# The square of the FFN's relu, computed by GpSimd from two relu buffers instead of by ScalarE

## The chip, the cores and the metric

The kernel runs on the 8 cores of one Trainium2 chip. The batch of 16 sequences is split evenly: each core computes two sequences of 2048 tokens by itself, with its own copy of the weights, and no core speaks to another. The metric is the device time in microseconds of the slowest core. Engines are called by the profile's short names: PE is TensorE, PEld its weight load, DVE is VectorE, ACT is ScalarE, POOL is GpSimd and SP is SyncE, which only issues transfers here.

## The reference

The layer is one hybrid decoder block. Each core needs, per token row of width 1024:

```
xn   = rms_norm(x)                                  # ln "x"
proj = xn @ w_in            (1024 x 2840)           # q, k, v, gates, retention inputs
mix  = concat[ nsa_mixer(...), retention_mixer(...) ]
h    = x + mix @ w_out      (1024 x 1024)
hn   = rms_norm(h)                                  # ln "h"
y    = h + square(relu(hn @ w_up)) @ w_down         (1024 x 4096, 4096 x 1024)
```

`nsa_mixer` is attention in three branches (compressed, selected blocks, sliding window) over 8 heads, `retention_mixer` a chunkwise recurrence over 4 heads. The change touches `square(relu(hn @ w_up))` alone: 4096 values for each token.

## The kernel before

**Stages.** The tokens of a core are cut into 8 chunks of 512 (NT = 8, index n). For each chunk there is an input projection, then attention and retention, then the output projection (`wout`) and the second norm. The FFN of chunk n-1 is not done after that chunk, but woven into the attention of chunk n; the FFN of the last chunk stands alone at the end. So there are seven woven stretches (n = 1 to 7) and one bare one. Below, "the first woven stretch" is that of n = 1.

**The FFN.** w_up is cut into 8 pieces `U0` to `U7` of 512 columns, w_down into 8 pieces `D0` to `D7` of 512 rows. A step `("up", n, fc, fs)` gives one 128 x 512 tile of hn @ w_up, transposed (128 FFN columns by 512 tokens): 8 matmuls on PE (L735) into one PSUM bank of a ring of four ("A", shared with the scores of attention). ACT then takes the relu of the bank into an fp32 SBUF tile `relu_t` (L919), waits for itself, and squares it into the bf16 tile `actT[fc % 4][:, fs, :]` (L924). There is one `relu_t` and there are four `actT` tiles. A step `("down", n, p, t, nh)` takes 8 matmuls (L751) over the `actT` tiles of fc = 2p and 2p+1 and adds the result to the residual on DVE (L1164). The chunks' order is: the ups of fc 0 to 3 (16 tiles), the 8 downs of p = 0, the ups of fc 4 and 5, the downs of p = 1, the ups of fc 6 and 7, the downs of p = 2, the downs of p = 3.

**What sets the order.** One generator, `order()`, yields all steps in one fixed sequence, and each engine's program walks through it and emits its part of every step. So each engine's queue has the same order. `merged(n)` weaves the attention steps and the FFN steps by hand-set weights. In attention, a score (PE L594 to L621) is exponentiated by ACT (L871) into one of four `PT` tiles, and the product with the values (PE L640) comes two scores later. DVE then scales and adds the branch (L1063 to L1086). The retention pieces (p = 0 to 8) are strewn between.

**Weights.** `WS` has four slots of 1 MB; the weight pieces go through them in the order of `keys`. The first use of a piece is a POOL transfer from the fp32 input, converted to bf16 (`load`, L1182 to L1197), and a second POOL transfer writes the bf16 piece to a DRAM copy (`keep`, L1202). All later uses are SP transfers from that copy (L1287). The FFN pieces are first used in the first woven stretch. At the step `wfree` of piece i, POOL waits until piece i+2 has landed, issues its `keep`, then waits for PE's last use of piece i and issues the load of piece i+4. From the second woven stretch on, POOL has nothing to do.

Of the kernel before, what the change touches and what calls it, by code (L numbers as in the profile page):

```python
# [7 lines left out]
F32 = mybir.dt.float32  # L8
BF16 = mybir.dt.bfloat16
ALU = mybir.AluOpType  # L10
AF = mybir.ActivationFunctionType
# [4 lines left out]
CH = 512  # L16
# [68 lines left out]
def build(NB=2, NCH=NCH_FULL, consts=None):  # L85
# [27 lines left out]
    pe, act, dve, pool, sp = nc.tensor, nc.scalar, nc.vector, nc.gpsimd, nc.sync  # L113

    with ExitStack() as es:
        def sb(name, shape, dt=F32):
            return es.enter_context(nc.sbuf_tensor("sb_" + name, list(shape), dt))[:]
# [79 lines left out]
        stm = sb("stm", [128, 4], F32)  # L197
        stv = sb("stv", [128, 4], F32)
        actT = [sb(f"actT{i}", [128, 4, CH], BF16) for i in range(4)]
        relu_t = sb("relu_t", [128, CH], F32)  # L200
        WS = [sb(f"WS{i}", [128, 4096], BF16) for i in range(4)]

        bank = [es.enter_context(nc.psum_tensor(f"pb{i}", [128, 512], F32))[:] for i in range(8)]
# [2 lines left out]

        names = ["const_in", "const_sw", "dve_init", "ident_in", "lnw1_in", "x_in0", "x_in1", "x_in2", "x_in3", "xs_in", "x_out0", "x_out1", "x_out2", "x_out3", "cs_in",
                 "pe_ln", "pe_proj", "pe_cmp", "pe_score", "pe_pv", "pe_ret", "pe_wout", "pe_up", "pe_down",
                 "act_ln", "act_proj", "act_cmp", "act_exp", "act_mask", "act_ret", "act_mix", "act_up",
                 "dve_ln", "dve_proj", "dve_cmp", "dve_branch", "dve_topk", "dve_ret", "dve_res",  # L210
                 "ws_in0", "ws_in1", "ws_in2", "ws_in3", "kept_in0", "kept_in1", "kept_in2", "kept_in3",
                 "kept_out0", "kept_out1", "kept_out2", "kept_out3"]
# [4 lines left out]
        def up(name, by=1):  # L217
            count[name] += by
            return sems[name], by

        def at(name):
            return sems[name], count[name]
# [537 lines left out]
        def act_program():  # L760
            slots = 0
            for st in order():
# [71 lines left out]
                elif kind == "kvg":  # L834
                    _, n, t = st
                    kt = (n % NCH) * 4 + t
                    act.wait_ge(*tok["kvg", n, t])
                    act.activation(vs_aug[:, kt, :, 0:64], bank[7][:, 0:128].rearrange("p (g d) -> p g d", g=2), AF.Copy)
                    act.activation(vw_aug[:, kt, :, 0:64], bank[7][:, 128:256].rearrange("p (g d) -> p g d", g=2), AF.Copy)
                    act.activation(gates[:, t, :], bank[7][:, 256:280], AF.Sigmoid).then_inc(*up("act_proj"))  # L840
                    evac[7] = tok["gates", n] = at("act_proj")
                elif kind == "rv":
                    _, n, t = st
                    b, ready = tok["rv", n, t]
                    act.wait_ge(*ready)
                    act.activation(rv[:, t, :], bank[b], AF.Copy).then_inc(*up("act_proj"))
                    evac[b] = tok["rv_rows", n, t] = at("act_proj")
                elif kind == "rg":
                    _, n, t = st
                    b, ready = tok["rg", n, t]  # L850
                    act.wait_ge(*ready)
                    act.activation(rgs[:, t, :], bank[b], AF.Silu).then_inc(*up("act_proj"))
                    evac[b] = tok["rgs", n] = at("act_proj")
                elif kind == "cmp1":
                    _, n, kv = st
                    if n == 0:
                        act.wait_ge(*tok["biasH", kv])
                    for mh in range(2):
                        b, ready = tok["hid", n, kv, mh]
                        act.wait_ge(*ready)  # L860
                        act.activation(HT[:, mh, :], bank[b][:, 0:64], AF.Silu,
                                       bias=biasH[:, kv * 2 + mh:kv * 2 + mh + 1]).then_inc(*up("act_cmp"))
                        evac[b] = tok["hidT", n, kv] = at("act_cmp")
                elif kind in ("c_score", "w_score", "s_score"):
                    b, lo, hi, ready = tok["score", st[1:], kind[0]]
                    slot = slots % 4
                    slots += 1
                    act.wait_ge(*ready)
                    if ("PT_read", slot) in tok:
                        act.wait_ge(*tok["PT_read", slot])  # L870
                    act.activation(PT[slot][:, lo:hi], bank[b][:, lo:hi], AF.Exp, scale=0.125).then_inc(*up("act_exp"))  # L871
                    evac[b] = tok["exp", st[1:], kind[0]] = at("act_exp")
                    tok["PT", st[1:], kind[0]] = slot, lo, hi
                elif kind == "maskT":
                    _, n, g = st
                    b, ready = tok["maskT", n, g]
                    act.wait_ge(*ready)
                    for r in range(4):
                        a = act.activation(QT[64:96, g * 4 + r, :], bankh[b][64:96, 0:512], AF.Copy)  # L879
                    a.then_inc(*up("act_mask"))  # L880
                    evac[b] = tok["maskrows", n, g] = at("act_mask")
                elif kind == "ret":
                    _, n, s, p = st
                    if p == 2:
                        b, ready = tok["y", n, s]
                        act.wait_ge(*ready)
                        if ("ysb_read", s % 2) in tok:
                            act.wait_ge(*tok["ysb_read", s % 2])
                        for hr in range(4):
                            act.activation(ysb[s % 2][:, hr, :], bank[b][:, hr * 128:(hr + 1) * 128], AF.Copy,  # L890
                                           accum_out=st1[:, n, s, hr:hr + 1])
                        for hr in range(4):
                            a = act.activation(ysq[:, hr, :], bank[b][:, hr * 128:(hr + 1) * 128], AF.Square,  # L893
                                               accum_out=st1[:, n, s, 4 + hr:5 + hr])
                        a.then_inc(*up("act_ret"))
                        evac[b] = tok["stats", n, s] = at("act_ret")
                    elif p == 5:
                        act.wait_ge(*tok["var", n, s])
                        act.activation(stv, stv, AF.Ln, bias=epsb).then_inc(*up("act_ret"))
                        act.wait_ge(*at("act_ret"))  # L900
                        act.activation(stv, stv, AF.Exp, scale=-0.5).then_inc(*up("act_ret"))
                        tok["ysd", n, s] = at("act_ret")
                        act.wait_ge(*tok["state", n, s])
                        act.activation(state_bf[0:64], state, AF.Copy).then_inc(*up("act_ret"))
                        tok["state_bf", n + (s == 3), (s + 1) % 4] = at("act_ret")
                    elif p == 7:
                        act.wait_ge(*tok["yscale", n, s])
                        act.wait_ge(*tok["stats", n, s])
                        for hr in range(4):
                            a = act.activation(ysb[s % 2][:, hr, :], ysb[s % 2][:, hr, :], AF.Identity,  # L910
                                               bias=st2[:, hr:hr + 1], scale=stv[:, hr:hr + 1])
                        a.then_inc(*up("act_ret"))
                        tok["ynorm", n, s] = at("act_ret")
                elif kind == "up":
                    _, n, fc, fs = st
                    b, ready = tok["up", n, fc, fs]
                    act.wait_ge(*ready)
                    act.wait_ge(*at("act_up"))
                    act.activation(relu_t, bank[b], AF.Relu).then_inc(*up("act_up"))  # L919
                    evac[b] = at("act_up")  # L920
                    act.wait_ge(*at("act_up"))
                    if fs == 0 and ("actT_read", fc % 4) in tok:
                        act.wait_ge(*tok["actT_read", fc % 4])
                    act.activation(actT[fc % 4][:, fs, :], relu_t, AF.Square).then_inc(*up("act_up"))  # L924
                    tok["actT", n, fc] = at("act_up")
                yield

        def dve_program():
# [242 lines left out]
        def pool_program():  # L1171
# [34 lines left out]
            for st in order():  # L1206
# [18 lines left out]
                elif kind == "consts":  # L1225
                    for i in range(2):
                        keep(i)
                elif kind == "wfree":
                    i = item[st[1]] + 2
                    if i < len(keys) and fresh[i]:  # L1230
                        keep(i)
                    i += 2
                    if i < len(keys) and fresh[i]:
                        pool.wait_ge(*tok["wlast", st[1]])
                        if fresh[i - 4]:
                            pool.wait_ge(*tok["kept", i - 4])
                        load(i)
# [123 lines left out]
```

## Time and profile before

| | us |
|---|---|
| median of 3 runs (lowest, highest) | 2410.98 (2406.55, 2614.07) |
| the profiled execution's own time | 2404.87 |
| its span on its slowest core (core 1) | 2403.8 |
| spans of the 8 cores | 2384.5 to 2403.8 |
| busy: PE, PEld, DVE, ACT, POOL | 1978.1, 1042.0, 1048.2, 1286.8, 45.2 |

The page is of core 1. "Busy" is the time in which an engine had an instruction running; PE busy is modelled, so the busy share of PE is not the share of its peak. An entry such as "A <- B: 71.6, 93, 2.0" in the view of waits says that engine and line A stood idle 71.6 us in 93 waits, the longest 2.0 us, each ended by B. On ACT two neighbouring instructions overlap in the records by about 0.09 us, so a 0.63 us instruction moves the next one by 0.54 us.

### The profile page before, as it was taken

Reading aid. Unit: us, or ns where it says so; the run is one execution under the profiler, and the core shown is the slowest. Engines: PE = TensorE matmul, PEld = TensorE weight load, DVE = VectorE, ACT = ScalarE, POOL = GpSimd, SP = SyncE. Lnnn points to the kernel's source line nnn. Section 1 sums busy time; section 2 is a strip of 40 time slices with the busy share of each in tenths; the row PEclk is TensorE's granted clock in tenths of the full one; section 3 lists DMA queues with packets and bytes.
Section 4 is the critical chain, followed back from the end, with each engine's and each line's share of the span. In section 5 each row is a group of like instructions: output and inputs, shape, how many; then the busy total and the mean of one; then the engine's idle time right before and its main releaser. Section 6 shows DMA issues by size and latency. Waiting matters only on the chain.

```text
span 2403.8 us, 45971 instructions; the slowest of 8 cores (2384.5 to 2403.8 us)
## 1 busy us (share of the span) xinstructions
PE 1978.1 (82%) x14192; PEld 1042.0 (43%) x14192; DVE 1048.2 (44%) x2491; ACT 1286.8 (54%) x3105; POOL 45.2 (2%) x70
## 2 busy tenths in 40 slices
PE   3536888888897888978899888988888888798899
PEld 1324444444444444444444444444444444344444
DVE  6435643537333373333734473444733346233312
ACT  3235556545765447655566455654466554665541
POOL 2100011000000000000000000000000000000000
PEclk9755999999999999999999899999999999899999
DMA  9950299954222342223433433234423243221533
GB/s 183 156 133 10 82 180 210 211 187 159 80 85 110 140 150 80 80 80 141 145 120 133 161 126 117 106 123 140 142 80 115 97 145 120 66 76 71 176 123 123
DMA packets 74854, 298.04 MB, mean 124 GB/s; under 512 B 8896, under 2 KB 29504, under 8 KB 49024
## 3 DMA queue, kind: packets, MB, share of 16 engines
q1 hardware_dynamic: 42912, 240.55, 28.3%
q0 software_dynamic: 31712, 54.56, 12.1%
q8 instruction: 128, 2.10, 0.3%
q14 instruction: 102, 0.84, 0.1%
HBM read 279.39 MB, written 43.52 MB: 134 GB/s over the span
## 4 chain that ended last, share of the span: by engine, by line
PE 58%; ACT 13%; issue 9%; DMA 9%; DVE 9%; ACTq 1%; DVEq 0%; POOL 0%; POOLq 0%; SPq 0%
PE pb L751 18%; PE pb L735 15%; PE pb L618 4%; PE pb L640 4%; ACT sb_PT L871 3%; PE pb L719 3%; DMA kept<-sb_WS 2%; PE pb L443 2%; PE pb L514 2%; ACT sb_relu_t L919 2%; PE pb L526 2%; DMA sb_WS<-w_in 2%; PE pb L459 2%; DMA sb_WS<-w_down 2%; DMA sb_WS<-w_up 2%
## 5 line engine op out<-in xcount | busy, mean ns | idle before, releaser
L871 ACT ACTIVATE sb_PT<-pb 128x512 bf16<-128x512 f32 (+3 forms) x1056 | 462.9, 487 | 357.5 <-PE pb L640 213.8
L735 PE MATMUL pb<-sb_T,sb_WS 128*128 128x512 bf16 x2048 | 515.4, 401 | 33.7 <-ACT sb_ysq L893 10.3
L751 PE MATMUL pb<-sb_WS,sb_actT 128*128 128x512 bf16 x2048 | 494.3, 388 | 4.5 <-DMA sb_WS<-w_down 3.2
L1164 DVE TENSOR_TENSOR sb_xh<-sb_xh,pb 128x512 f32<-128x512 f32 x256 | 175.7, 686 | 411.1 <-PE pb L751 410.9
L735 PEld LDWEIGHTS pb<-sb_T,sb_WS 128*128 128x128 bf16 x2048 | 198.2, 102 | 279.6 <-issue 98.7
L751 PEld LDWEIGHTS pb<-sb_WS,sb_actT 128*128 128x128 bf16 x2048 | 197.9, 99 | 225.6 <-issue 24.5
L919 ACT ACTIVATE sb_relu_t<-pb 128x512 f32<-128x512 f32 x256 | 152.8, 597 | 210.6 <-PE pb L735 209.6
L618 PE MATMUL pb<-sb_QT,sb_ksT 96*128 96x512 bf16 (+3 forms) x640 | 220.4, 362 | 29.6 <-ACT sb_QT L879 19.8
L640 PE MATMUL pb<-sb_vs_aug,sb_PT 128*128 128x65 bf16 x2176 | 171.3, 195 | 19.3 <-ACT sb_PT L871 16.1
L640 PEld LDWEIGHTS pb<-sb_vs_aug,sb_PT 128*128 128x128 bf16 x2176 | 133.8, 99 | 117.7 <-issue 46.4
L924 ACT ACTIVATE sb_actT<-sb_relu_t 128x512 bf16<-128x512 f32 x256 | 161.1, 629 | 28.2 <-ACT sb_relu_t L919 2.0
L1063 DVE TENSOR_SCALAR sb_rd<-pb 128x4 f32<-128x4 f32 x192 | 30.4, 158 | 318.2 <-PE pb L640 245.8
L459 PE MATMUL pb<-sb_T,sb_WS 128*128 128x512 bf16 x704 | 167.0, 382 | 2.5 <-DMA sb_wv<-cmp_wv 2.5
L640 PE MATMUL pb<-sb_vw_aug,sb_PT 128*128 128x65 bf16 x720 | 77.4, 199 | 55.0 <-ACT sb_PT L871 53.9
L719 PE MATMUL pb<-sb_WS,sb_T 128*128 128x512 bf16 x512 | 117.0, 391 | 0.0
L604 PE MATMUL pb<-sb_QT,sb_kwT 96*128 96x384 bf16 (+1 forms) x352 | 99.4, 293 | 18.2 <-DVE sb_sctmp L1075 8.5
L980 DVE TENSOR_TENSOR sb_T<-pb,sb_lnw 128x1024 bf16<-128x1024 bf16 x64 | 77.4, 1222 | 79.7 <-PE pb L443 79.5
L459 PEld LDWEIGHTS pb<-sb_T,sb_WS 128*128 128x128 bf16 x704 | 68.1, 98 | 78.3 <-issue 5.9
L640 PEld LDWEIGHTS pb<-sb_vw_aug,sb_PT 128*128 128x128 bf16 x720 | 54.4, 101 | 87.8 <-issue 68.3
L618 PEld LDWEIGHTS pb<-sb_QT,sb_ksT 96*128 96x128 bf16 x640 | 63.9, 100 | 47.8 <-issue 39.2
L443 PE MATMUL pb<-sb_ident,sb_tokx 128*128 128x128 bf16 x256 | 24.9, 255 | 71.2 <-DVE sb_tokx L973 68.1
L719 PEld LDWEIGHTS pb<-sb_WS,sb_T 128*128 128x128 bf16 x512 | 51.6, 101 | 62.2 <-issue 6.5
(179 smaller groups left out, 2529.3 us busy)
## 6 DMA issues: line engine op xcount, KB each, us to landing
sb_WS<-kept SPq DMA_DIRECT2D x175, 1024.0 KB, 5.1
kept<-sb_WS POOLq DMA_DIRECT2D x25, 1024.0 KB, 12.5
sb_xh<-x SPq DMA_DIRECT2D x32, 512.0 KB, 4.7
out<-sb_xh SPq DMA_DIRECT2D x32, 512.0 KB, 2.9
sb_xs<-x SPq DMA_DIRECT2D x28, 512.0 KB, 5.7
sb_WS<-w_up POOLq DMA_DIRECT2D x8, 1024.0 KB, 18.8
sb_WS<-w_down POOLq DMA_DIRECT2D x8, 1024.0 KB, 19.4
sb_WS<-w_in POOLq DMA_DIRECT2D x5, 1024.0 KB, 22.7
```

Source lines behind the costliest of these rows:

```text
L459: mm = pe.matmul(bank[b], w[:, kc, COL[k]:COL[k] + 128], T8[0][:, kc, :], start=kc == 0, stop=kc == 7, skip_group_check=True)
L604: mm = pe.matmul(bank[b][:, lo:hi], kwT[:, g, kt * 128:(kt + 1) * 128], QT[:, hq, lo:hi], start=True, stop=False, skip_group_check=True)
L618: mm = pe.matmul(bank[b][:, lo:hi], ksT[:, g, kt * 128:(kt + 1) * 128], QT[:, hq, lo:hi], start=True, stop=dg < 0, skip_group_check=True)
L640: mm = pe.matmul(o3[:, qs, :], pt[:, qs * 128:(qs + 1) * 128], v[kind], start=first and qs == lo // 128, stop=last, skip_group_check=True)
L719: mm = pe.matmul(bank[b], T8[1][:, kc, t * 128:(t + 1) * 128], w[:, kc, :], start=kc == 0, stop=kc == 7, skip_group_check=True)
L735: mm = pe.matmul(bank[b], w[:, kc, fs * 128:(fs + 1) * 128], T8[1][:, kc, :], start=kc == 0, stop=kc == 7, skip_group_check=True)
L751: mm = pe.matmul(bank[b], actT[fc % 4][:, fs, t * 128:(t + 1) * 128], w[:, fs, nh * 512:(nh + 1) * 512], start=fc % 2 == 0 and fs == 0, st ...
L871: act.activation(PT[slot][:, lo:hi], bank[b][:, lo:hi], AF.Exp, scale=0.125).then_inc(*up("act_exp"))
L919: act.activation(relu_t, bank[b], AF.Relu).then_inc(*up("act_up"))
L924: act.activation(actT[fc % 4][:, fs, :], relu_t, AF.Square).then_inc(*up("act_up"))
L980: dve.tensor_tensor(dst[:, :, t * 128:(t + 1) * 128], bankh[b].rearrange("p (j q) -> p j q", j=8), lnw.unsqueeze(2).broadcast_to([128, 8, ...
L1164: dve.tensor_tensor(dst, dst, bank[b], ALU.add).then_inc(*up("dve_res"))
```

## The change

`relu_t` becomes two tiles. ACT does the relu alone, into tile `fs % 2`, once the product that read this tile two ups earlier is done (`relu_read`). The bank is given back after the relu, as before. POOL gets a part in the step `up`: it waits for the relu, for `fs == 0` also for the last down that read the `actT` slot (a wait that ACT had before), and multiplies the relu tile by itself into `actT`. The downs on PE now wait for POOL's semaphore `pool_up`. Before the change POOL had no arithmetic on data; its queue held only the loads and keeps.

```
-        relu_t = sb("relu_t", [128, CH], F32)
+        relu_t = [sb(f"relu_t{i}", [128, CH], F32) for i in range(2)]
...
                     b, ready = tok["up", n, fc, fs]
                     act.wait_ge(*ready)
-                    act.wait_ge(*at("act_up"))
-                    act.activation(relu_t, bank[b], AF.Relu).then_inc(*up("act_up"))
-                    evac[b] = at("act_up")
-                    act.wait_ge(*at("act_up"))
-                    if fs == 0 and ("actT_read", fc % 4) in tok:
-                        act.wait_ge(*tok["actT_read", fc % 4])
-                    act.activation(actT[fc % 4][:, fs, :], relu_t, AF.Square).then_inc(*up("act_up"))
-                    tok["actT", n, fc] = at("act_up")
+                    if ("relu_read", fs % 2) in tok:
+                        act.wait_ge(*tok["relu_read", fs % 2])
+                    act.activation(relu_t[fs % 2], bank[b], AF.Relu).then_inc(*up("act_up"))
+                    evac[b] = tok["relu", n, fc, fs] = at("act_up")
...
+                elif kind == "up":
+                    _, n, fc, fs = st
+                    pool.wait_ge(*tok["relu", n, fc, fs])
+                    if fs == 0 and ("actT_read", fc % 4) in tok:
+                        pool.wait_ge(*tok["actT_read", fc % 4])
+                    pool.tensor_tensor(actT[fc % 4][:, fs, :], relu_t[fs % 2], relu_t[fs % 2],
+                                       ALU.mult).then_inc(*up("pool_up"))
+                    tok["actT", n, fc] = tok["relu_read", fs % 2] = at("pool_up")
```

## Rows read from the trace of the kernel before

**Rows 1.** The page: busy time by engine.

```profile
PE 1978.1 (82%) x14192; PEld 1042.0 (43%) x14192; DVE 1048.2 (44%) x2491; ACT 1286.8 (54%) x3105; POOL 45.2 (2%) x70
```

**Rows 2.** The page's chain that ended last, by engine.

```profile
PE 58%; ACT 13%; issue 9%; DMA 9%; DVE 9%; ACTq 1%; DVEq 0%; POOL 0%; POOLq 0%; SPq 0%
```

**Rows 3.** Stretches: their length, then busy (count) by engine, clock, DMA, GB/s.

```profile
320.00:510.00 190.00, 160.73 (x1156) 83.50 (x1156) 74.81 (x221) 111.28 (x290) 20.07 (x30) 0.96 0.94 203
596.00:815.00 219.00, 184.51 (x1389) 96.68 (x1388) 78.23 (x230) 131.97 (x333) 0.00 (x0) 0.95 0.29 107
...
2287.00:2404.00 117.00, 112.55 (x512) 50.49 (x512) 22.44 (x33) 39.23 (x64) 0.00 (x0) 0.98 0.34 126
```

**Rows 4.** The page's groups of the relu and the square.

```profile
L919 ACT ACTIVATE sb_relu_t<-pb 128x512 f32<-128x512 f32 x256 | 152.8, 597 | 210.6 <-PE pb L735 209.6
...
L924 ACT ACTIVATE sb_actT<-sb_relu_t 128x512 bf16<-128x512 f32 x256 | 161.1, 629 | 28.2 <-ACT sb_relu_t L919 2.0
```

**Rows 5.** Waits of PE, whole span: us in total, times, longest.

```profile
PE pb L640 <- ACT sb_PT L871: 71.6, 93, 2.0
...
PE pb L640 <- DVE sb_o_nsa L1073: 15.8, 12, 2.4
...
PE pb L735 <- ACT sb_ysq L893: 10.3, 9, 2.4
PE pb L604 <- DVE sb_sctmp L1075: 8.5, 6, 2.1
PE pb L735 <- ACT sb_relu_t L919: 6.4, 10, 1.1
PE pb L735 <- ACT sb_PT L871: 6.0, 13, 0.9
PE pb L618 <- ACT sb_ysq L893: 5.4, 4, 1.9
```

**Rows 6.** Timeline of the second woven stretch: start, length, engine, line, [idle before].

```profile
626.13 0.63 ACT L924 ACTIVATE sb_actT<-sb_relu_t 128x512 bf16<-128x512 f32 x1
...
627.07 0.19 PE L640 MATMUL pb<-sb_vw_aug,sb_PT 128*128 128x65 bf16 x1 [0.61 <-ACT sb_PT L871]
...
643.45 0.63 ACT L924 ACTIVATE sb_actT<-sb_relu_t 128x512 bf16<-128x512 f32 x1
643.99 0.26 ACT L871 ACTIVATE sb_PT<-pb 128x128 bf16<-128x128 f32 x1
...
644.39 0.19 PE L640 MATMUL pb<-sb_vw_aug,sb_PT 128*128 128x65 bf16 x1 [1.51 <-ACT sb_PT L871]
```

**Rows 7.** Groups of DVE: the same shape as POOL's product, and a small product.

```profile
L1142 DVE TENSOR_TENSOR sb_t1y<-sb_t1y,sb_retw 128x512 f32<-128x512 f32 x32 | 22.0, 687 | 11.2 <-ACT sb_t1y L910 11.1
...
L1067 DVE TENSOR_TENSOR sb_ff<-sb_rdi,sb_gates 128x4 f32<-128x4 f32 x192 | 31.9, 166 | 20.0
```

**Rows 8.** Timeline of ACT in the bare stretch at the end.

```profile
2334.79 0.60 ACT L919 ACTIVATE sb_relu_t<-pb 128x512 f32<-128x512 f32 x1 [0.35 <-PE pb L735]
...
2336.51 0.60 ACT L919 ACTIVATE sb_relu_t<-pb 128x512 f32<-128x512 f32 x1 [0.41 <-PE pb L735]
```

**Rows 9.** Timeline of POOL's queue in the first woven stretch.

```profile
333.61 0.56 POOL L1202 DMA_DIRECT2D kept<-sb_WS  x1 [6.36 <-DMA sb_WS<-w_up]
334.61 0.88 POOL L1192 DMA_DIRECT2D sb_WS<-w_up  x1 [0.43 <-issue]
345.41 0.56 POOL L1202 DMA_DIRECT2D kept<-sb_WS  x1 [9.91 <-DMA sb_WS<-w_up]
345.96 0.74 POOL L1195 DMA_DIRECT2D sb_WS<-w_down  x1
```

**Rows 10.** Timeline of ACT there: third relu of U0, second and third of U1.

```profile
334.34 0.60 ACT L919 ACTIVATE sb_relu_t<-pb 128x512 f32<-128x512 f32 x1 [0.97 <-PE pb L735]
...
344.02 0.60 ACT L919 ACTIVATE sb_relu_t<-pb 128x512 f32<-128x512 f32 x1 [0.41 <-PE pb L735]
...
346.69 0.57 ACT L919 ACTIVATE sb_relu_t<-pb 128x512 f32<-128x512 f32 x1
```

More of the change, by code:

```diff
@@ L208, in build @@
                  "pe_ln", "pe_proj", "pe_cmp", "pe_score", "pe_pv", "pe_ret", "pe_wout", "pe_up", "pe_down",
-                 "act_ln", "act_proj", "act_cmp", "act_exp", "act_mask", "act_ret", "act_mix", "act_up",
+                 "pool_up", "act_ln", "act_proj", "act_cmp", "act_exp", "act_mask", "act_ret", "act_mix", "act_up",
                  "dve_ln", "dve_proj", "dve_cmp", "dve_branch", "dve_topk", "dve_ret", "dve_res",
```

## The prediction

> **What bounds the kernel now.** I read the busy shares first: PE is busy 82% of the span, ACT 54%, DVE 44%, POOL 2% [rows 1]. ACT is not full on average, so taking work from it can help only where PE waits for it. The chain that ended last says the same: 58% PE, 13% ACT, 9% DVE, 9% transfers, 9% unexplained issue time [rows 2]. Then the stretches. In a woven stretch such as the second, PE is busy 184.5 of 219 us and ACT 132.0, so PE has 34 us of holes; in the bare stretch at the end PE is busy 112.6 of 117 us, with nothing to win; in the first woven stretch the transfer engines are busy 94% of the time against 29% later, since POOL brings in the fp32 weights there [rows 3]. So the kernel is held by PE's order of work plus many short holes, and the question is how many holes a square on ACT makes.
>
> The view of waits gives the holes that ACT ended and that lie in woven stretches: 71.6 us in 93 waits of the value product for an exp, and 10.3, 6.4, 6.0 and 5.4 us in 36 more, of ups and scores. Together 99.7 us in 129 waits, 0.77 us each [rows 5].
>
> **Part 1, what is removed from ACT.** A square's record is 0.629 us, and 28.2 us of idle stands ahead of the 256 of them, 0.11 each (ACT waiting for its own relu) [rows 4]. The instruction behind a square starts 0.54 us after it (643.99 against 643.45) [rows 6]. So each removed square frees 0.54 + 0.11 = 0.65 us of ACT's queue. 32 of the 256 are in the bare stretch, where ACT itself idles about 0.4 us between two ups [rows 8], and are worth nothing. The other 224 free 146 us of ACT. That is the ceiling if each stood in PE's way, and the 99.7 us of waits is a lower one.
>
> Not each wait has a square ahead of it. Ups and downs cost PE the same (32 tiles of 8 matmuls each in a chunk) and are woven in at an even rate, so squares stand in about half of a woven stretch: I take half of the 129 waits, 64. How much does such a wait shrink? Two cases from the timeline. At 643.45 a square, then the exp, then a value product that waited 1.51 us: the exp was held by the square, the full 0.65 us comes back. At 626.13 a square, and a value product at 627.07 that had waited 0.61 us [rows 6]; between them stands only a short exp whose scores came from PE while the square ran (PE was itself held until the relu), so nearly nothing was lost to the square, about 0.1 us. I take the mean of the two, 0.38 us: 64 x 0.38 = **24 us gained**. Bounds: 0 (each earlier exp only moves the hole to the next wait) and 129 x 0.65 = 84 us.
>
> **Part 2, the product on POOL.** No row has POOL computing on a tile. The nearest row is DVE's product of the same shape, fp32 128x512: 0.69 us [rows 7]. Above, the trace gives no bound, so I ask from which duration it matters. In the bare stretch relus follow each other at 2336.51 - 2334.79 = 1.72 us [rows 8]; with two relu tiles, the relu of an up waits for the product of two ups before, so a product of up to 1.72 us costs nothing at any length of run. In the woven stretches ups come further apart. I take it to be below 1.72 us, as 0.69 us is the only row that I have: cost 0. The downs read `actT` at least 8 downs or 8 ups after its last piece is begun, some 14 us at 1.72 us a piece, which hides the later end of a product.
>
> The Trainium skill (GPSIMD Engine Reference, section 3.1 Elementwise — side-by-side cycle accounting) measures 4497 ns for a two-input fp32 `tensor_tensor` of 2048 elements on GpSimd, from which I estimate 1.1 us for 512. By that figure too this term would be 0.
>
> **Part 3, POOL's queue.** The products stand in it behind the keeps and loads, only in the first woven stretch. Who waits: relu number three of a piece on ACT, then the exps queued behind that relu, then PE. Case U0: POOL issues the load of U3 from 334.61 for 0.88 us, so the first product starts at 335.5 and ends at 336.2 (at 0.69 us) or 337.2 (at 1.72). The third relu stood at 334.34 [rows 9, 10]: 2 to 3 us late. Case U1: POOL waits 9.91 us for the landing of U2, then issues the load of D0 until 346.70, and the first product ends at 347.4 to 348.4; the third relu stood at 346.69 [rows 9, 10]: 0.7 to 1.7 us late, but PE and ACT are then already behind by what U0 cost, so it adds nearly nothing. The weights arrive at their own pace, and once PE has slipped behind it the wait is covered. I take **4 us lost**; bounds 0 and 8 pieces x 3 us = 24. The reverse, a load held back by a product, is part of this: a load waits for PE's last use of a piece and now for the relu and product as well, about 2 us, where POOL would otherwise mostly sit in the wait for a landing (9.91 us in the case above). The moved wait on `actT` costs nothing: those reads are ahead of the up in PE's own queue.
>
> **Sum.** -24 + 4 = -20 us against the profiled execution's 2404.9, so 2385. The median of the runs shown, 2411.0, stands 6 us above that execution; set on it, the forecast is **2391 us**, 0.8% faster. That is within 2%, which is about what a measurement of this kernel can tell from no change.
>
> **Rivals.**
>
> *The whole relief comes through.* If ACT's lateness is handed on through DVE (branches, norms) to waits that rows 5 book under DVE, or 0.65 us comes back at nearly each of the 129 waits, the gain is 60 to 84 us less 4: about 2340. For: waits are a chain, one late exp delays four later steps. Against: ACT idles long elsewhere, so a late exp is mostly caught up. Chance 0.12.
>
> *DVE and POOL hold each other up, and the gain is eaten.* After each value product DVE runs a row of small dependent operations before PE gets its bank back; one of them is a product of two SBUF tiles of 0.166 us [rows 7]. If it cannot run while POOL computes, it waits half a product on average, 0.35 to 0.87 us (by the lengths above). In the compressed branch a head has a single score, and PE already waits for the DVE row there: 15.8 and 8.5 us, in 18 waits [rows 5]. There are 8 such heads a stretch, 56 in seven: 56 x 0.35 to 0.87 = 20 to 49 us if each hits, and half of that as POOL is idle about half of the time, 10 to 25 us. Net with the sum above: -10 to +5, some 2408 on the median. Against: DVE is idle 56% of the span. The trace cannot decide it, as POOL computes nothing in it. The Trainium skill (SBUF — State Buffer, section Who interferes with whom) states it as a rule: a DVE instruction with two SBUF inputs contends with a GpSimd instruction that reads SBUF, and the later one is blocked for the whole of the other. By it this would be the likelier half of the cases; no row of this kernel shows it so far. Chance 0.26.
>
> *POOL's queue stalls the first woven stretch (slower).* Place: the keep's wait ahead of the products of each U piece. If PE does not fall behind once but is held at each piece, since the landings that POOL waits for are paced by loads that POOL itself issues late, the price is 3 us in each of 8 pieces plus 2 us for each of the 12 FFN loads issued behind a product, 24 + 24 = 48 us; less 20 to 24 of gain, +25: 2435. It decides from 24 us on. Against: the landing above came 9.91 us after POOL began to wait, whatever PE did. Chance 0.11, for half of it a small loss (2415).
>
> *The product is slow (slower by more than 2%).* From 1.72 us on it paces the bare stretch, and from some 2.8 us on (219 us / 2 for 32 ups, less the rest of the attention) the woven ones. At 4 us: 32 x (4 - 1.72) = 73 us in the bare one and 224 x 1.2 = 269 us in the others, far over 2700. Chance 0.06.
>
> **How the numbers follow.** Forecast 0.45, whole relief 0.12, ports 0.26, queue 0.11, slow product 0.06. The likeliest case alone spans 2375 to 2405. The range takes in the port case, the small half of the queue case and the near edge of the whole relief: 2362 to 2424. Faster by over 2% (below 2363): the whole relief, 0.12. Slower by over 2% (above 2459): the slow product and a little of the queue, 0.07. Within 2%: 0.81.
>
> **What would show it.** Step 1: ACT busy falls by 161 us to about 1126; PE's wait for exps falls from 71.6 us to about 50, and the woven stretches from the second on are each some 4 us shorter. Step 2: POOL's product has a row, below 1.72 us; the bare stretch stays at 117 us; the relu does not wait for POOL after the first woven stretch. Step 3: relus wait for POOL in the first woven stretch alone, some 10 us in all, and it is a few us longer. Ports: DVE's small product has a mean well over 0.166 us, or idles ahead of it while POOL is busy. The forecast fails if a woven stretch gets no shorter though the waits for exps shrink, or if the relu waits for POOL everywhere.

## The result

The changed kernel has a median of 2371.95 us over 4 runs (2366.48 to 2598.82) against 2410.43 us before; the ratio is 0.9838 with a 95% interval of 0.9812 to 0.9864, so 1.6% faster, some 39 us. The profiled execution took 2371.63 us. In some executions the cores of one die show a lower granted clock and take longer: medians and ranges are of all runs, ratios leave those executions out, and e8 is read from the cores 4 to 7, which kept their clock. The forecast was 2391 us, 20 us faster: the direction was right and the time lies in the stated range, but the gain is about twice what the sum gave.

Page of the changed kernel: busy time by engine, the chain by engine, and the group of the product on POOL.

```profile
PE 1976.6 (83%) x14192; PEld 1042.1 (44%) x14192; DVE 1094.4 (46%) x2491; ACT 1132.4 (48%) x2849; POOL 314.9 (13%) x326
...
PE 63%; DVE 11%; ACT 10%; issue 8%; DMA 7%; DVEq 1%; ACTq 0%; POOL 0%; SPq 0%; POOLq 0%
...
L1229 POOL TENSOR_TENSOR sb_actT<-sb_relu_t 128x512 bf16<-128x512 f32 x256 | 269.2, 1053 | 1660.9 <-ACT sb_relu_t L920 1660.9
```

Against [rows 1, 2]: ACT lost 154 us of busy time (161 us of squares, less a few us in longer records of the exps) and went from 13% to 10% of the chain. DVE gained 46 us of busy time with the same 2491 instructions, and two points of the chain. The product has its row, 1053 ns.

Waits of PE in the changed kernel (total, times, longest), to be read beside [rows 5]:

```profile
PE pb L640 <- ACT sb_PT L871: 39.7, 76, 1.8
...
PE pb L690 <- DVE sb_innb L1110: 19.4, 10, 3.7
...
PE pb L640 <- DVE sb_o_nsa L1069: 17.4, 14, 2.9
PE pb L604 <- DVE sb_sctmp L1071: 11.9, 7, 3.0
```

The wait of the value product for an exp fell from 71.6 us to 39.7. The waits that DVE ends grew a little each; the first of the three is, in the kernel before:

```profile
PE pb L690 <- DVE sb_innb L1114: 15.9, 9, 2.8
```

**Where the time went, by stretch.** I cut every core's trace at the first output projection matmul of each chunk and took the mean over the 8 cores of what each piece lasts, less the same for the kernel before. Piece 0 is the lead-in up to chunk 0's output projection and has no FFN in it, pieces 1 to 7 each hold one woven stretch (with the projection work around it), and the last is the bare stretch. Two profiles of the same changed kernel stand in the table; where they differ shows the scatter. The sums of 2 to 7 differ by 4 us, from two cores of e3 that took some 15 us or more longer than its other six; over the cores 4 to 7 they are -40.2 and -39.8. Piece 0 runs as good as the same work in all of these kernels and still differs by up to 7 us, so no difference there is read as an effect. All in us, minus is shorter; the labels are those of the experiments below.

| kernel | 0 | 1 | 2 | 3 | 4 | 5 | 6 | 7 | bare | sum of 2 to 7 |
|---|---|---|---|---|---|---|---|---|---|---|
| changed | -2.1 | +5.7 | -6.0 | -9.5 | -4.3 | +1.4 | -8.3 | -12.5 | -0.3 | -39.2 |
| changed, again (e3) | -2.1 | +4.6 | -5.6 | -9.4 | -4.1 | +4.7 | -7.7 | -13.2 | -0.3 | -35.3 |
| e1 no square | -3.2 | -1.6 | -8.6 | -8.8 | -5.3 | -6.2 | -6.2 | -12.7 | -0.9 | -47.8 |
| e2 products beside | -4.1 | +2.4 | +0.5 | +1.1 | +0.6 | +3.0 | +0.5 | +2.9 | +0.4 | +8.6 |
| e4 first stretch on ACT | -3.5 | -0.3 | -7.0 | -10.3 | -4.3 | -0.5 | -7.9 | -12.7 | -0.8 | -42.7 |
| e5 inverse in PSUM | +1.0 | +4.5 | -7.1 | -6.9 | -1.9 | -0.5 | -8.8 | -14.1 | +0.3 | -39.3 |
| e6 e4 and e5 together | -0.5 | +1.8 | -6.7 | -6.8 | -2.1 | -0.9 | -7.1 | -13.6 | -0.4 | -37.2 |
| e7 keeps on SP | -1.1 | +0.9 | -6.3 | -9.6 | -4.2 | +1.1 | -8.1 | -12.9 | -0.3 | -40.0 |
| e9 half on POOL | -5.8 | +1.0 | -4.5 | -3.2 | -0.7 | +0.3 | -2.1 | -8.5 | -1.1 | -18.7 |
| e10 product and side product | -3.6 | +16.2 | -3.3 | -6.2 | -4.2 | +3.4 | -6.0 | -13.6 | +0.1 | -29.9 |
| e11 relu in bf16 | -4.9 | +5.7 | -6.2 | -9.5 | -4.3 | +1.4 | -7.9 | -13.0 | -0.3 | -39.5 |

So the changed kernel gains 39 us in the six later woven stretches, loses 6 in the first, and the bare one is untouched.

### The profile page after: what moved, and what is told of

Same layout as the page of the kernel before. It is cut to its first block, busy times and chain, and to the rows that moved or that the text cites. A ratio compares the mean times of both kernels' runs of the same rounds, so it can differ in the third digit from the quotient of the medians.

```text
span 2370.6 us, 45969 instructions; the slowest of 8 cores (2348.8 to 2370.6 us)
## 1 busy us (share of the span) xinstructions
PE 1976.6 (83%) x14192; PEld 1042.1 (44%) x14192; DVE 1094.4 (46%) x2491; ACT 1132.4 (48%) x2849; POOL 314.9 (13%) x326
## 4 chain that ended last, share of the span: by engine, by line
PE 63%; DVE 11%; ACT 10%; issue 8%; DMA 7%; DVEq 1%; ACTq 0%; POOL 0%; SPq 0%; POOLq 0%
PE pb L751 19%; PE pb L735 17%; PE pb L618 5%; PE pb L640 4%; PE pb L719 3%; PE pb L443 2%; DMA kept<-sb_WS 2%; PE pb L514 2%; PE pb L459 2%; DMA sb_WS<-w_in 2%; PE pb L526 2%; ACT sb_PT L871 2%; PE pb L604 2%; DVE sb_xh L1152 1%; ACT sb_tokb L782 1%
## 5 line engine op out<-in xcount | busy, mean ns | idle before, releaser
L1229 POOL TENSOR_TENSOR sb_actT<-sb_relu_t 128x512 bf16<-128x512 f32 x256 | 269.2, 1053 | 1660.9 <-ACT sb_relu_t L920 1660.9
L604 PE MATMUL pb<-sb_QT,sb_kwT 96*128 96x384 bf16 (+1 forms) x352 | 100.0, 294 | 26.0 <-DVE sb_sctmp L1071 11.9
```

The costliest lines, as they stand in the source:

```text
L604: mm = pe.matmul(bank[b][:, lo:hi], kwT[:, g, kt * 128:(kt + 1) * 128], QT[:, hq, lo:hi], start=True, stop=False, skip_group_check=True)
L1229: pool.tensor_tensor(actT[fc % 4][:, fs, :], relu_t[fs % 2], relu_t[fs % 2], ALU.mult).then_inc(*up("pool_up"))
```

## The experiments

The theory after the result: freeing ACT is worth more than the sum said; POOL's products hold DVE up and take some back; and in the first woven stretch POOL's queue takes back more. Times are ratios to the kernel before, run in the same session as the experiment.

### e1: the relief alone

```
-                    act.activation(relu_t, bank[b], AF.Relu).then_inc(*up("act_up"))
-                    evac[b] = at("act_up")
...
-                    act.activation(actT[fc % 4][:, fs, :], relu_t, AF.Square).then_inc(*up("act_up"))
+                    act.activation(actT[fc % 4][:, fs, :], bank[b], AF.Relu).then_inc(*up("act_up"))
+                    evac[b] = tok["actT", n, fc] = at("act_up")
```

> The kernel before with the square left out: ACT writes the relu itself as bf16 into actT, so the output lacks the square. ACT has the relief of the change, POOL and its queue stay as before. Theory (the holes that ACT's squares made in PE are worth about 50 us; POOL's blocking of DVE and the queue of the first woven stretch took part of it back): 45 to 55 us faster than before, about 2360, that is 8 to 18 us faster than the changed kernel, and no loss in the first woven stretch. Rival (the moved product costs nothing on POOL): the same as the changed kernel, about 2372. Rival (the gain does not come from ACT's queue but from something that POOL's part changes): no faster than 2400.

Median 2351.99 us, ratio 0.9783 (0.9763 to 0.9803): 47 to 57 us faster, and 17 us faster than the changed kernel by the mean spans of the profiles (-53.4 against -35.9 us from the kernel before); by the runs of the same session (e3) it is 14 to 17. The waits of its profile:

```profile
PE pb L640 <- ACT sb_PT L871: 39.8, 77, 1.8
```

This is the same figure as in the changed kernel: the relief of PE's waits for exps is complete in both, so the change gets the whole relief and loses its 14 to 17 us elsewhere. The rival that the moved product is free falls, and so does the one that the gain comes from anything but ACT's queue.

The mean over the six cores whose matmul records are complete, of PE's idle time by the engine that ended it, says the same. ACT ended 191 us before, 139 in e1 and 142 in the changed kernel; DVE ended 193, 200 and 211. So the relief is 49 to 52 us, and most of the loss shows in DVE's 18 us more, 11 of them beyond e1's.

### e2: POOL's product beside the old kernel

```
+                elif kind == "up":
+                    _, n, fc, fs = st
+                    pool.wait_ge(*tok["relu", n, fc, fs])
...
+                    pool.tensor_tensor(side_out, side_in, side_in, ALU.mult).then_inc(*up("pool_up"))
```

> The kernel before, with both activations on ACT, and in addition one fp32 128x512 product on POOL behind each relu, from a constant tile into a tile that nobody reads. No engine waits for it. It leaves only what a product on POOL does to others while it runs. Theory (DVE instructions with two SBUF inputs are held while POOL computes): 5 to 20 us slower than before, DVE's 128x4 product at a mean of about 290 ns instead of 166. Rival (the longer DVE records of the changed kernel hide under other work): within 3 us of before, though the product's record is as long. Rival (they are long for another reason than POOL): mean 166 ns and no change of time.

Median 2412.19 us, ratio 1.0028 (1.0013 to 1.0043): 3 to 10 us slower, by 7.2 us in the mean of the cores' spans, at the low end of what was expected. Leaving out piece 0, where no product runs, it is 11.3 us: 8.6 in stretches 2 to 7, 2.4 in the first, 0.4 in the bare one. DVE's small product in the kernel before is in [rows 7]; here it is in e2, in the changed kernel, and in e10 with two products an up (group rows, count, busy and mean ns):

```profile
L1070 DVE TENSOR_TENSOR sb_ff<-sb_rdi,sb_gates 128x4 f32<-128x4 f32 x192 | 44.3, 231 | 21.1 <-DVE sb_rdi L1068 1.4
```

```profile
L1063 DVE TENSOR_TENSOR sb_ff<-sb_rdi,sb_gates 128x4 f32<-128x4 f32 x192 | 56.2, 293 | 20.0
```

```profile
L1064 DVE TENSOR_TENSOR sb_ff<-sb_rdi,sb_gates 128x4 f32<-128x4 f32 x192 | 84.2, 438 | 20.0
```

166, 231, 293 and 438 ns for an instruction on 128x4 numbers. In the changed kernel 33 of its 192 records are over 200 ns, and each of the 33 overlaps a product on POOL and ends 0.02 to 0.03 us after a product ends. In 32 of them the product had begun first, and the 33rd is shown under e4. In 13 others DVE's instruction began up to 0.13 us ahead of the product, and it took its 0.17 us as ever. The mean that was expected of e2, 290 ns, was too high: with the square still on ACT the products fall on other moments. Now the cost can be added up over stretches 2 to 7: e1's -47.8 and e2's +8.6 make -39.2, which is the changed kernel's value. That the two meet to the tenth is chance, as the scatter is up to 4 us; a third term in these stretches would have to be smaller than that.

### e3: the changed kernel again

> The changed kernel itself, so that the others of this call have it on the same chip. All theories: 36 to 42 us faster than before.

Median 2369.02 us, ratio 0.9856 (0.9823 to 0.9889).

### e4: the first woven stretch left on ACT

```
+                    if n == 0:
...
+                        act.activation(actT[fc % 4][:, fs, :], relu_t[fs % 2], AF.Square).then_inc(*up("act_up"))
+                        tok["actT", n, fc] = tok["relu_read", fs % 2] = at("act_up")
...
-                elif kind == "up":
+                elif kind == "up" and st[1] > 0:
```

> The changed kernel, but in the first woven stretch (FFN of chunk 0) ACT does the square as before; POOL does it from the second on. Theory (the 8 us lost in the first woven stretch come from products queued behind the waits for landings): the first woven stretch is 6 to 9 us shorter than in the changed kernel, the total about 2364. Rival (the stretch is longer since POOL's arithmetic holds up the transfers' descriptors, or since DVE is blocked there as elsewhere): as above as far as the stretch goes, but then no relu waited long for POOL in the changed kernel. Rival (the loss is in the pace of the weights, and PE only waits elsewhere): the same time as the changed kernel, 2372.

Median 2360.68 us, ratio 0.9820 (0.9799 to 0.9841), 7 to 8 us below e3 in the same session. The first woven stretch goes from +5.7 and +4.6 to -0.3. What happened there is seen in the changed kernel's timeline (start, length, engine, [idle before]), here the lines of POOL, of DVE's small product and of the third relu:

```profile
408.84 0.61 POOL L1198 DMA_DIRECT2D kept<-sb_WS  x1 [2.66 <-DMA sb_WS<-w_down]
409.45 0.89 POOL L1188 DMA_DIRECT2D sb_WS<-w_up  x1
...
410.05 3.38 DVE L1063 TENSOR_TENSOR sb_ff<-sb_rdi,sb_gates 128x4 f32<-128x4 f32 x1
...
410.35 3.04 POOL L1229 TENSOR_TENSOR sb_actT<-sb_relu_t 128x512 bf16<-128x512 f32 x3
...
411.51 0.60 ACT L920 ACTIVATE sb_relu_t<-pb 128x512 f32<-128x512 f32 x1 [0.51 <-POOL sb_actT L1229]
```

POOL waited for a landing, issued a keep and a load, and had by then two products behind it and a third soon. It did three without a pause, and DVE's 0.17 us instruction took 3.38 us, to the end of the third. Its record begins 0.3 us ahead of the first product's, while POOL was still issuing the load; in the kernel before, the same instruction kept its 0.17 us beside such an issue, so that first part is not explained. The bunching is no single case: over the eight cores of the changed kernel 9 records of this instruction are longer than 1.1 us, in e10 22, up to 7.5 us beside eight products in a row, and in e7 none. The third relu waited 0.51 us for its tile. So the queue does two things at once: it makes ACT wait (only 3.4 us in 3 waits in this stretch, of 6.0 us in 6 waits over the whole kernel) and it bunches products, which holds DVE for longer than one product.

The waits of POOL between 300 and 520 us, in the kernel before and in the changed one, suggest a third:

```profile
POOL kept L1202 <- DMA sb_WS<-w_down: 65.2, 7, 11.1
POOL kept L1202 <- DMA sb_WS<-w_up: 55.7, 6, 10.9
```

```profile
POOL sb_actT L1229 <- ACT sb_relu_t L920: 43.0, 24, 5.2
POOL kept L1198 <- DMA sb_WS<-w_up: 28.1, 6, 9.9
POOL kept L1198 <- DMA sb_WS<-w_down: 24.5, 5, 8.4
```

Before, POOL sat at the landings for 121 us and so issued the next transfer as soon as one had come. Now it sits 43 us in waits for relus, and meets the landings with 53 us of waiting instead of 121, so keeps, and the loads behind them, are issued later after the landing than before. What that alone costs no run separates. That is the part which the prediction put at next to nothing ("where POOL would otherwise mostly sit in the wait for a landing").

### e5 and e6: DVE's small product with one SBUF input

```
-                    dve.reciprocal(rdi[x], rd[x]).then_inc(*up("dve_branch"))
+                    inv = bank[b][:, 300:304]
+                    dve.reciprocal(inv, rd[x]).then_inc(*up("dve_branch"))
                     dve.wait_ge(*at("dve_branch"))
-                    dve.tensor_tensor(ff[x], rdi[x], gate, ALU.mult)
+                    dve.tensor_tensor(ff[x], inv, gate, ALU.mult)
...                  (compressed branch only, ahead of sctmp)
+                        dve.reciprocal(rdi[x], rd[x]).then_inc(*up("dve_branch"))
+                        dve.wait_ge(*at("dve_branch"))
```

> The changed kernel, but DVE's 128x4 product of each branch (the one whose records grew most) reads its reciprocal from spare columns of the PSUM bank that it works on, so that it has one SBUF input only; the compressed branch computes its reciprocal a second time for SBUF, 64 small instructions more. Theory (only DVE instructions with two SBUF inputs are held while POOL computes): this product is back at about 170 ns with POOL computing as much as before, the other two-input instructions stay long, and the kernel is 2 to 6 us faster than the changed one. Rival (POOL holds every DVE instruction, or the small one is long for its place in the row): it stays near 290 ns. Rival (the holes it makes are hidden): short again, but the same time.

e5: median 2368.73 us, ratio 0.9838 (0.9825 to 0.9851). The small product in e5, and PE's wait for the last DVE step of the compressed branch:

```profile
L1064 DVE TENSOR_TENSOR sb_ff<-pb,sb_gates 128x4 f32<-128x4 f32 x192 | 31.1, 162 | 21.3 <-DVE pb L1062 1.6
```

```profile
PE pb L604 <- DVE sb_sctmp L1074: 18.8, 13, 4.0
```

162 ns, with POOL computing as much as ever; 56 of the 192 overlap a product and none takes over 0.17 us. So it is the second SBUF input that lets POOL hold this instruction. The other groups of the changed kernel agree: the DVE products with one input in PSUM, as `otmp`, and the reciprocal keep their length (425 and 178 ns in both kernels), and the groups that grew have two SBUF inputs, but for one. That one does not fit: 16 `tensor_scalar` of 128x4 numbers with a single SBUF input (`thr`) went from 170 to 314 ns and end with the product too; why, no run shows. The time did not move (stretches 2 to 7 sum to -39.3 against -39.2 and -35.3). The wait on `sctmp` grew from 11.9 us in 7 to 18.8 in 13: the second reciprocal, needed in SBUF, stands just there. So the expected 2 to 6 us did not come; whether a repair without that extra instruction would bring it stays open.

> The two repairs together: the square of the first woven stretch on ACT, and the reciprocal in PSUM. If the two losses are apart from each other: the sum of their gains, 10 to 14 us faster than the changed kernel, about 2358. If the loss of the first woven stretch is itself mostly DVE being held by products that POOL does back to back: less than the sum.

e6 (both edits): median 2369.64 us, ratio 0.9852 (0.9839 to 0.9865), first woven stretch +1.8, no better than e5. The sum of gains that I expected is not there: next to e4, which has the same first stretch, stretches 2 to 7 give back 5.5 us (-37.2 against -42.7). So e5's edit costs at least what it saves, and in the first stretch, with no product on POOL, it can only cost (+1.8 against e4's -0.3).

### e7: the keeps issued by SP

```
                     i = item[st[1]] + 2
-                    if i < len(keys) and fresh[i]:
+                    if i < len(keys) and fresh[i] and keys[i][1] not in "UD":
                         keep(i)
...                  (in SP's part of the same step)
+                    if i < len(keys) and fresh[i] and keys[i][1] in "UD":
+                        sp.wait_ge(*tok["w", keys[i]])
+                        sp.dma_start(kept_d[place[keys[i][1:]], :, 0:width(i)],
+                                     WS[i % 4][:, 0:width(i)]).then_inc(*up(f"kept_sp{i % 4}", 16))
```

> The changed kernel, all products on POOL, but the transfers that write the FFN's bf16 pieces to DRAM are issued by SP's queue, which takes over the wait for each landing; POOL's queue then holds only loads and products. Theory (the first woven stretch loses its 6 us since products stand behind waits for landings): the relu waits for POOL no more, no DVE instruction is held longer than about 1.1 us, and that stretch is 4 to 7 us shorter, total about 2365. Rival (the loss there is that loads stand behind products, which themselves stand behind PE's ups): the long holds go, but the stretch stays within 2 us of the changed kernel's.

Median 2364.86 us, ratio 0.9825 (0.9813 to 0.9838). The first woven stretch is +0.9 instead of +5.7 and +4.6: 4 to 5 us come back with all products on POOL. Its POOL queue in that stretch (timeline):

```profile
408.18 1.04 POOL L1230 TENSOR_TENSOR sb_actT<-sb_relu_t 128x512 bf16<-128x512 f32 x1 [0.86 <-ACT sb_relu_t L921]
410.22 1.04 POOL L1230 TENSOR_TENSOR sb_actT<-sb_relu_t 128x512 bf16<-128x512 f32 x1 [1.01 <-ACT sb_relu_t L921]
```

Products follow their relus one by one; DVE's longest small product is 1.04 us. The relu waits for POOL 2.0 us in those two waits. So the loss of the first stretch, 7.3 us against e1 (5.7 + 1.6), is 2.4 us of held DVE as measured by e2, and by subtraction 4.9 us of the queue. e7 takes away 4.8 of them (3.7 against e3) and leaves 2.5 us against e1, which is e2's figure again. Loads still stand behind products in e7, so the rival that this order alone is the loss falls: it needs the keeps' waits ahead of the products. How the 4.9 us split between late relus, longer holds and late transfers no run separates.

### e8: a second square on ACT

```
+                    act.activation(side, relu_t, AF.Square).then_inc(*up("act_up"))
                     act.activation(actT[fc % 4][:, fs, :], relu_t, AF.Square).then_inc(*up("act_up"))
```

> The kernel before, but ACT does each square twice, the first time into a tile that nobody reads. It asks what 0.65 us of ACT behind each up costs PE. Revised theory (nearly each wait of PE for ACT had a square ahead of it, and leaving out the 224 squares of the woven stretches gave 53 us, 0.24 us each): the second square costs at least as much as the first, 50 to 90 us slower than before, about 2470. The prediction's sizing (only half of the waits feel a square, 24 us for all): 24 to 35 us slower. The bare stretch should keep its length in both, since ACT idles there.

The ratio is 1.0239 (1.0192 to 1.0285). On the cores 4 to 7 the mean span is 2452.1 us against 2396.6 before, +55.5 us. The stretches 2 to 7 sum to +52.1 on these cores, the first gives +7.4, and the bare one -0.9. PE's waits for exps go on in the same line, here on core 5:

```profile
PE pb L641 <- ACT sb_PT L872: 96.9, 97, 2.0
```

Some 39, 71 and 97 us on these cores with no, one and two squares. Taking the square away gave 53 us and adding one costs 55, about 0.24 us of the kernel for each square of the woven stretches, and no sign of a bend between them. By PE's waits over 0.15 us that ACT ended it is 53 us less and 42 us more; the rest of e8's 55 us stands in PE's own busy records, 16 us on core 5, and is not explained. The two steps are not quite equal on ACT either: a square that is taken away frees 0.73 us (relu to square 0.69 and square to the next instruction 0.54, where a relu alone takes 0.49), a second one adds 0.54. The prediction's sizing, 24 us, is outside. The revised theory's reason, a square ahead of nearly each wait, is wrong too, as the count below shows.

### e9: half of the squares moved

```
+                    if fs % 2 == 0:
...                      (square on ACT, as before)
-                elif kind == "up":
+                elif kind == "up" and st[3] % 2 == 1:
```

> Two relu tiles, and only the ups with odd fs have their square on POOL; those with even fs have it on ACT. If relief and losses are in proportion to the squares moved: about half of the change, 16 to 22 us faster than before, about 2387. If the first squares taken away bring most (the rest of ACT's queue then fits into PE's gaps): 28 us or more, 2378 or less, and with half of POOL's holding of DVE it could equal the changed kernel.

Median 2385.28 us, ratio 0.9897 (0.9860 to 0.9933). Stretches 2 to 7 give -18.7, 48% of the changed kernel's -39.2: there the net of relief and loss goes in proportion to the squares moved. In the first stretch it does not. It is +1.0 where half of the way from no change to +5.7 would be +2.9, so half of the products bring less than half of the loss there.

### e10: two products an up

A first form of this run did the product itself twice into `actT`. It has no time, as its second write did not wait for the first. Here the second product goes into a tile of its own.

```
                     pool.tensor_tensor(actT[fc % 4][:, fs, :], relu_t[fs % 2], relu_t[fs % 2],
                                        ALU.mult).then_inc(*up("pool_up"))
...
+                    pool.tensor_tensor(side_out, retw, retw, ALU.mult).then_inc(*up("side"))
```

> The changed kernel, and behind each product on POOL a second one from a constant tile into a tile that nobody reads: 2.1 us of POOL for an up. In the bare stretch ups come each 1.73 us in runs of 16, 8 and 8. Prediction's theory (from 1.72 us on POOL paces the bare stretch): up to 16 x 0.37 = 6 us longer; rival (two relu tiles and four banks hold five ups): the bare stretch keeps its length. In the woven stretches, if held DVE instructions cost in proportion to POOL's busy time: 7 to 15 us more than the changed kernel from the second stretch on; in the first woven stretch, where products stand before loads, 5 us more or beyond.

Median 2389.22 us, ratio 0.9916 (0.9883 to 0.9949). Against the changed kernel the first woven stretch loses 10.5 us more (+16.2), stretches 2 to 7 lose 9.3 more, about the 8.6 of e2 once more. The bare stretch keeps its length (+0.1), with 2.1 us of POOL for ups that come each 1.73 us. The chain there, in order of time:

```profile
2278.85 29.55 PE pb L736 x128
2308.41 13.81 PE pb L752 x64
2322.22 13.81 PE pb L736 x64
```

Up and down matmuls follow without a gap, and a run of 64 takes the same 13.81 us as in the changed kernel. The prediction's limit of 1.72 us was too strict. It is the pace that an endless run would allow. The explanation, argued from the buffers and not measured, is that over a run of 16 ups two relu tiles and four banks take up the lag of 16 x 0.4 = 6 us. Even the ACT waits that this made (15.2 us, 12 times, over the whole kernel) did not reach PE in that stretch.

### e11: the relu tiles in bf16

```
-        relu_t = [sb(f"relu_t{i}", [128, CH], F32) for i in range(2)]
+        relu_t = [sb(f"relu_t{i}", [128, CH], BF16) for i in range(2)]
```

> The changed kernel with the two relu tiles in bf16, so the relu is rounded before it is squared and POOL reads half the bytes. If POOL's product is paced by bytes: its record falls below 0.8 us, DVE's 128x4 product falls from about 290 to about 240 ns, and the kernel is 2 to 5 us faster than the changed one. If it is paced by elements: 1.04 us and 2370 as before.

Median 2368.01 us, ratio 0.9821 (0.9783 to 0.9858); the table's row is that of the changed kernel within 1 us from piece 1 on. The product is as long:

```profile
L1229 POOL TENSOR_TENSOR sb_actT<-sb_relu_t 128x512 bf16<-128x512 bf16 x256 | 269.3, 1053 | 1650.5 <-ACT sb_relu_t L920 1650.4
```

So the product's pace does not hang on the bytes that it reads. Its output was bf16 in both.

## Why the prediction was right or wrong, point by point

- **What bounds the kernel.** Right: PE with many short holes. The whole change in time is in the woven stretches, and the bare one stayed at its length.
- **Part 1, the gain: the step that failed.** The term was 24 us and measures 53 (e1). It was 64 waits x 0.38 us, and the step that failed is mainly the second factor, what such a wait shrinks by. PE runs the same 14192 matmuls in the same order with and without the squares, so each wait can be laid beside itself (core 1, the kernel before against e1; three more cores give the same within 1 us and 3 waits). From the first output projection on, ACT ended 178 waits of PE, 141 us. Ahead of 86 of them a square stood in ACT's unbroken work before the instruction that ended the wait, with no idle time over 0.15 us between. Those 86 shrank by 52.0 us, 0.60 each. The other 92 changed by 0.8 us in all. Of the 129 waits of [rows 5], 77 had a square ahead and shrank by 0.61 us each; 39 had none, and 13 lie before any FFN, where the prediction thought all to be in woven stretches. Another 9, in lines that it did not list, gave 5 us. So the share of a half was right for all waits (86 of 178) and a little low for the listed ones (64 for 77, 5 us). The shrink of 0.38 us for 0.61 is the larger miss, 18 us over 77 waits. It was the mean of two cases of [rows 6], and the second was misread. Here are the same two value products without squares:

```profile
618.64 0.19 PE L640 MATMUL pb<-sb_vw_aug,sb_PT 128*128 128x65 bf16 x1
...
635.23 0.19 PE L640 MATMUL pb<-sb_vw_aug,sb_PT 128*128 128x65 bf16 x1 [0.79 <-ACT sb_PT L871]
```

The wait put at 0.1 us lost its whole 0.61 us, and the other went from 1.51 to 0.79, by 0.72, as 45 of the 86 did within 0.02 us: a square frees 0.73 us of ACT and not 0.65. The upper bound of 84 us did hold the value.
- **Part 2, the product.** Right that it costs nothing by its length: 1.04 us in the median. DVE's row, 0.69 us, was too short as a neighbour. The estimate from the Trainium skill (GPSIMD Engine Reference, section 3.1), 1.1 us, was the closer one. The claim on when it would begin to matter, 1.72 us, was wrong (e10).
- **Part 3, POOL's queue.** Forecast 4 us lost, measured 3.7 to 4.8 (e7 against the changed kernel and e3), with the held DVE of that stretch on top, 7.3 in all. The place and the order of size were right. The path was in part: relus waited for POOL 3.4 us there, not some 10, and 2.6 us in 3 waits later, where none was expected, so the nearness of 4 us is partly luck. The case for U0 was right: in the changed kernel the third relu waited 2.17 us for POOL at 331.19. What was missing was the bunch: products that POOL owes are done back to back, and hold DVE for 3.4 us.
- **The rival of DVE and POOL holding each other up** was part of the truth, not a rival: it happened beside the forecast. Priced at 10 to 25 us, it measures 8.6 us in stretches 2 to 7 and 11.3 us in all (e2). The prediction set it to zero in the sum, as no row showed it, and then gave it a quarter of the chance; a cost that a known mechanism makes likely belonged into the sum. The Trainium skill's rule (SBUF — State Buffer, section Who interferes with whom: a DVE instruction with two SBUF inputs contends with a GpSimd instruction that reads SBUF, and the later one is blocked) is borne out by e5, with one input 162 ns and with two 293, and the holding for a whole instruction by the small product's longest record of 1.04 us in e7, where no products follow each other at once, and by DVE's record ending with the product's in all 33 long cases.
- **The rivals of a slow product and of a stalled first stretch** did not come about. The rival of the whole relief, 60 to 84 us, was nearer to the relief itself (53 us) than the forecast's 24, but neither of its reasons held: the idle time of PE that DVE ended did not shrink without squares (193 to 200 us), and 77 of the 129 waits felt a square, not nearly each. Some 14 to 17 us were given back, so its time of 2340 was too low.
- By these terms the sum of the changed kernel's spans is -53.4 (relief) + 8.6 (DVE held in 2 to 7) + 2.4 + 4.9 (first stretch) = -37.5; its measured mean span is -35.9. The 4.9 was itself found by subtraction, so this sum tests only the stretches 2 to 7 and the ends; the two missing us are in piece 0 and the bare stretch.

Of the kernels run, e4 is the fastest that computes the whole layer: 2360.68 us, 0.3 to 0.4% below the changed kernel in the same session. Its interval overlaps that of e3, so by time alone the order is not settled; what sets it apart is the first woven stretch, 5 to 6 us shorter.

## What to carry to other kernels

Count the waits that stand behind the instruction that is taken away, one by one in the timeline, and price them from many cases, not from two. Here a wait with the square anywhere in the unbroken work ahead of it shrank by 0.60 us on average, most often by all that the square cost ACT, and the other waits did not change. An elementwise operation moved to POOL costs by what it does to DVE's two-input instructions, and this can be measured by itself with a product that nobody waits for. If the queue that takes the work also waits for transfers, move those waits to another queue or leave that stretch where it was.

## What the runs showed of the hardware

- POOL's fp32 product of 128x512 takes 1.04 us in the median (1.03 to 1.59), and the same with bf16 inputs. The 7 records over 1.2 us on core 7 of the changed kernel all began while DVE's 0.69 us product of the retention, with two SBUF inputs, was running: the hold works both ways.
- A DVE instruction that is held by POOL is not let in between two products that follow each other without a pause: one of 0.17 us lasted 3.38 us beside three products (3.04 us), and up to 7.5 us in e10.
- DVE's product of 128x4 numbers is the one that pays most: 24 of the 46 us that DVE's busy time grew in the changed kernel are in its 192 records.
